# A new step table for the attention stage of a two-layer hybrid decoder on eight NeuronCores

## The chip, the cores and the metric

The kernel runs on the 8 NeuronCores of one Trainium2 chip. Each core works on one of the 8 batch rows and never talks to the others; the weights are the same for all. A core has TensorE (PE, matmuls), VectorE (DVE), ScalarE (ACT), GpSimd (POOL) and SyncE (SP, which here only issues DMAs). The metric is the device time of the slowest core in microseconds (us). The engines run their own instruction streams in program order and wait for each other by semaphores only.

## The reference

```python
for i in range(DEPTH):                       # DEPTH = 2, x is (8, 2048, 1024)
    h = rms_norm(x, pre_mix_norm[i])
    z = h @ w_in[i]                          # 1024 -> 2560, split over four groups
    out_a = rms_norm(merge_heads(moba_attention(qa, ka, va)), ...)   # 4 heads of 64, rotary,
                                             # own block + top-3 earlier blocks of 256 keys
    out_b = rms_norm(spatial_gating(z_b, ...), ...)                  # gMLP, chunks of 128
    out_c = rms_norm(conformer_conv(z_c, ...), ...)                  # GLU, conv 31, LayerNorm, swish, 1x1
    out_d = merge_heads(rms_norm(diff_attention(q1, q2, k1, k2, vd, lam)) * (1 - lam_init))
    y = concat([out_a, out_b, out_c, out_d]) @ w_out[i]
    x = x + rms_norm(y, post_mix_norm[i])
    u = causal_dwconv(rms_norm(x, pre_ffn_norm[i]) @ w_up[i], ...)   # 1024 -> 5632, width 3
    x = x + rms_norm((gelu(g) * val) @ w_down[i], post_ffn_norm[i])
    x = x + sigmoid(rms_norm(x, pe_gate_norm[i]) @ w_pe_gate[i]) * (p[i] @ w_pe_proj[i])
```

## The kernel before

Activations lie transposed (features on the 128 partitions, positions along the row), in 4 tiles of 512 positions. A layer has three parts: an early part (input norms, the first K, Q, V projections, the gMLP and GLU projections), the attention stage, and a dense part (output projection, feed-forward, gate). The change touches the attention stage alone, which runs once in each of the two layers by the same table.

The table is `MIXER_ORDER`, a text of 904 words. `mixer_order()` keeps a list of steps for each word and, going through the text, takes the next step of that word's list; the result is one list of steps, `REST`. Every engine goes through this same list (`pe_token`, `act_token`, `dve_token`, `pool_token`) and issues what it has to do for each step. So the place of a word in the table sets the place of its work in the queues of all engines at once, and only in relation to the work of the same engine; between the engines semaphores decide.

The attention runs in four phases: (a, heads 0 and 1), (d, heads 0 and 1), (a, 2 and 3), (d, 2 and 3), where a is the block-sparse and d the differential attention. A phase has 4 units of a or 8 of d, one for each tile of 512 queries (d: and head); a unit has one step for each 128 keys up to the diagonal, 240 in all. The words are:

- `S`: scores of one key step on PE into one of two pairs of PSUM banks (L844, on the diagonal also a mask matmul L846), then the exponential on ACT into one of four tiles `P` (L1126). `V`: the product with V on PE (L863).
- `E`: DVE copies a unit's sums out of PSUM into the only tile `ocp` (L1474). `F1`: ACT takes their reciprocal by Ln and Exp into `lnd` (L1134 to L1140). `F2`: DVE multiplies, for a into `catT` (two instructions, L1482), for d into `ocp` (L1485) and `ods` (L1492).
- `p0` and `proj`: the two halves of a K or Q projection on PE (L781), then ACT copies it to `zb` (L1106) and DVE multiplies by the cosine table `rope` (L1399, tile `t`). `rot`: a rotation matmul on PE (L790), the sine product on DVE (L1405, tile `t`), the sum on POOL (L1716 for a, L1727 for d). `v0` and `vp`: the V projection (L803) and its copy by DVE (L1419). `qm`: DVE makes four masked copies of a Q tile of d (L1465). `km`, `gm`, `gt`: the means of the key blocks (L1425) and the choice of blocks.
- `diag`: DVE builds four (at last three) of the 31 diagonal matrices of the convolution (L1519). `dc`: convolution matmuls (L913), after the last of a tile a DVE copy (L1580). `l0` to `l5`, `lq`, `pw`, `pw2`: LayerNorm, swish and the 1x1 product of the conformer group; of these `l2` has POOL products `yn` (L1793), `l3` DVE's L1607.
- `nqX`, `nsX`, `noX`: the three parts of the output norm of group X: squares on POOL (L1736), sums on PE and Ln and Exp on ACT (L762, L1077, L1079), the product on DVE (L1361).
- `pc`: POOL issues one DMA that casts a block of the dense part's weights to bf16 in HBM (L1742, L1744). `ld`: POOL issues one load of a weight block (L1686); it waits until the block's slot is free.

The fillers (`p0`, `rot`, `v0`, `ns`, `dc` and so on) share two PSUM banks, taken in turn by `ring_fill`; a bank is taken again only when ACT or DVE has emptied it. The table `rope` holds the cosine and sine for a or d and is loaded anew by SP (L1896) at each change of phase, as soon as DVE has done the last `rot` of the phase before.

Of the kernel before, what the change touches and what calls it, by code (L numbers as in the profile page):

```python
# [25 lines left out]


MIXER_ORDER = """
S gm0 mm S p0 S proj S V pc nqb mm S rot S V V gt0 V S p0 pc E proj V F1 S diag nqb gm0 V p0 proj nsb S F2 S p0 rot V proj V ld V rot
S v0 nqb vp gt0 diag nob S V V nsb S rot V S nsb E v0 nob V S vp F1 diag v0 S vp V diag F2 nqb ld S v0 S V S pc pc nsb V nob vp diag S pc diag V V  # L30
S p0 E S proj S diag V S V nob V S V S V V p0 diag S proj S V V F1 rot F2 p0 S V V S rot proj V qm S V S p0 S V V qm S S pc proj pc S V S V rot V
S ld V S V rot S V E qm S V S V dc pc S dc F1 V dc F2 V qm dc pc S S pc V V S dc S nqd0 V S V E V F1 dc V dc qm F2 S S dc E p0 qm S proj p0 F1 V
S rot F2 V proj V S S V rot S p0 proj S nsd0 V V S rot S V V E p0 proj v0 S nod0 F1 vp pc v0 S rot vp V F2 S V v0 km pc S S V V V E S V qm S vp V V S
S qm v0 F1 vp V S nqd0 S p0 F2 proj V S V V pc S V rot S nsd0 ld V V S p0 V S proj S V S p0 proj nod0 rot S E S V p0 ld V V S proj dc F1 V dc rot pc
S pc V F2 ld pc S V dc dc S V rot S dc S V V S gm1 dc S V V V S S gt1 dc S dc S V V V pc S dc dc E gm1 V V F1 S S V dc gt1 dc S S V F2 dc S dc V S
S V nsd0 dc V dc V S V S E dc S V S V V S V nqd0 dc pc S V V S F2 pc dc V S S dc nod0 F1 dc S V V dc S dc diag S V S V V S S V S V pc S V dc S V S V V
S S V pc V S S V V S V p0 S E proj nqd0 F1 V pc V S V F2 p0 S proj S V rot S p0 S E proj V V rot F2 p0 F1 proj S nqa rot S V V diag S V nsd0 v0
S V rot vp S nod0 S pc V ld V nsa v0 S V E S vp pc V diag F1 noa S v0 vp S v0 V nqa S S V F2 V ld nsa S vp V S V V diag diag S S V V S diag V V E S p0
S proj noa S p0 pc proj pc V rot F1 V V F2 diag nqa rot S V S qm p0 S proj S V nsa V S S diag V p0 V qm S proj S V S pc rot rot V S noa V
S pc V V ld V S S E V S qm V S dc F1 S V V qm F2 V E S qm V S qm nqa dc S dc F1 S F2 nsa pc V dc V V S pc S V dc S F1 S dc dc E S V V F2 dc V  # L40
S nqd1 pc V S E V S nsd1 V S dc S V V l0 noa S pc lq dc l1 V F2 F1 S V S l2 dc S V S V nqd1 nod1 V dc S V lq l3 S V V S l4 E S qm F1
S V l4b dc qm V dc F2 S V dc dc l5 S V S V S V dc l4c nsd1 S V S l0 dc V l1 nod1 S V l2 pc V S pw dc S S V V dc S pc V nqc F1 V E S dc l3 dc pw2 dc l4
S S dc V S V V l4b S l4c dc l0 S F2 pc V S lq nsc V dc V S S V V l1 noc pc S l5 S l2 E dc V pw S V dc S dc pw2 nqd1 F1 V V V S S S V l3 V nqc pc l4
S lq dc l4b nsd1 V dc F2 V S S nsc dc l5 S noc l4c S l0 l1 V S V V V S nod1 V S V pw V l2 S V nqc S l3 E S V S pw2 S l4 F2 noc pc V F1 S V V S l4b V
S nsc V l4c V V S S S pc V S pw l5 V S S pw2 V S V S V V E S F2 V V pc nsc nqc V F1
"""


# [1998 lines left out]
```

## Time and profile before

| | us |
|---|---|
| median of 3 runs | 2269.53 (2269.18 to 2278.13) |
| profiled execution, its own time | 2270.82 |
| its span (first to last instruction, core 0, the slowest) | 2269.3 |
| spans of the 8 cores | 2255.8 to 2269.3 |
| attention stage of layer 0 | 131.8 to 504, 372.2 |
| attention stage of layer 1 | 1247 to 1617, 370.0 |

All views are of core 0 unless said. The page gives the share of each engine in the span. The view of stretches gives busy time in a window. The list of waits adds up, for each pair of lines, how long an engine stood before the one until the other was done. The timeline gives single instructions with the idle time before them in brackets and what ended it. A matmul's length in the timeline is from its start to its last result; the next one starts before that.

### The profile page before, as it was taken

What the parts mean: (1) busy time and instruction counts of PE and PEld (TensorE: products, weight loads), DVE (VectorE), ACT (ScalarE), POOL (GpSimd) and SP (SyncE); (2) the same over time, 40 slices, a digit from 0 to 9 for tenths busy, and PEclk for the clock granted to TensorE, in tenths of its full rate; (3) what the DMA queues carried; (4) which work ended last, traced back from release to release, by engine and by line L of the source; (5) the groups of instructions that cost most, each with busy time, mean ns of one, the idle gap of its engine ahead of it and who ended that gap; (6) DMA issues with size and microseconds to landing.
All of it is one profiled execution on the core that took longest, in us unless ns stands there. A gap on an engine that the chain in (4) does not pass through costs nothing.

```text
span 2269.3 us, 40628 instructions; the slowest of 8 cores (2255.8 to 2269.3 us)
## 1 busy us (share of the span) xinstructions
PE 2112.6 (93%) x11344; PEld 991.3 (44%) x11344; DVE 1404.5 (62%) x2121; ACT 1418.7 (63%) x2238; POOL 968.3 (43%) x979
## 2 busy tenths in 40 slices
PE   5999999989999999999889999989899999999998
PEld 2544545434344344444345554544344434444443
DVE  5675636655867837475676763565468586474746
ACT  5757788986645637273454878889767373463623
POOL 4452513436645507162616433234377173351622
PEclk9999999999999999999999999999999999999999
DMA  8527455621464354443543357473214645444326
GB/s 203 123 36 103 73 73 107 96 90 49 140 179 141 128 178 140 145 143 111 156 143 62 59 89 98 70 131 81 88 54 141 180 135 165 148 138 149 130 88 197
DMA packets 68674, 270.12 MB, mean 119 GB/s; under 512 B 8336, under 2 KB 10128, under 8 KB 64816
## 3 DMA queue, kind: packets, MB, share of 16 engines
q1 hardware_dynamic: 55456, 210.30, 28.6%
q0 software_dynamic: 13008, 57.22, 17.3%
q8 instruction: 107, 1.75, 0.3%
q14 instruction: 103, 0.84, 0.1%
HBM read 305.83 MB, written 57.67 MB: 160 GB/s over the span
## 4 chain that ended last, share of the span: by engine, by line
PE 60%; issue 10%; POOL 9%; DVE 8%; ACT 6%; DMA 5%; SPq 0%; DVEq 0%; POOLq 0%; ACTq 0%
PE psp L1033 13%; PE psp L1043 11%; PE psp L844 6%; PE psp L863 6%; PE psp L1022 4%; PE psp L781 4%; PE psp L913 4%; POOL yt L1807 4%; POOL fT L1820 3%; PE psp L766 3%; PE psp L1054 2%; DVE tap L1641 2%; PE psp L803 2%; DMA wdns<-wdn_s 2%; DMA xst<-xT 1%
## 5 line engine op out<-in xcount | busy, mean ns | idle before, releaser
L1033 PE MATMUL psp<-hT_sb,wups 128*128 128x512 bf16 x2816 | 627.7, 379 | 21.4 <-DVE tap L1643 14.9
L1126 ACT ACTIVATE P<-psp 128x1024 bf16<-128x1024 f32 x480 | 413.3, 891 | 93.7 <-PE psp L846 47.5
L1033 PEld LDWEIGHTS psp<-hT_sb,wups 128*128 128x128 bf16 x2816 | 270.3, 98 | 363.3 <-issue 48.5
L1043 PE MATMUL psp<-fT,wdns 128*128 128x512 bf16 x1408 | 314.5, 379 | 8.7 <-DMA wdns<-wdn_s 5.1
L1641 DVE SCALAR_TENSOR_TENSOR tap<-psp,pv_sb,tap 128x511 f32<-128x511 f32 x352 | 262.5, 746 | 78.2 <-ACT tap L1341 66.4
L1341 ACT ACTIVATE tap<-psp,pv_sb 128x512 f32<-128x512 f32 x352 | 268.7, 774 | 36.6 <-PE psp L1033 34.2
L1643 DVE SCALAR_TENSOR_TENSOR tap<-psp,pv_sb,tap 128x510 f32<-128x510 f32 x352 | 263.5, 749 | 38.4 <-DVE tap L1641 2.3
L1267 ACT ACTIVATE sq<-psp 128x512 bf16<-128x512 f32 x128 | 76.3, 596 | 289.7 <-PE psp L1043 254.5
L1820 POOL TENSOR_TENSOR fT<-tap 128x512 bf16<-128x512 f32 x176 | 226.0, 1286 | 54.2 <-ACT tap L1346 51.4
L1633 DVE TENSOR_SCALAR yt<-psp,pv_sb 128x512 f32<-128x512 f32 x96 | 72.0, 750 | 273.8 <-ACT sq L1267 273.8
L1807 POOL TENSOR_TENSOR yt<-yt,rsY 128x512 f32<-128x512 f32 x128 | 170.1, 1334 | 116.3 <-ACT rsY L1272 116.3
L1840 POOL TENSOR_TENSOR tap<-tap,corr 128x4 f32<-128x4 f32 x132 | 34.9, 264 | 428.4 <-DVE tap L1643 428.4
L1043 PEld LDWEIGHTS psp<-fT,wdns 128*128 128x128 bf16 x1408 | 136.5, 98 | 178.9 <-issue 17.4
L844 PE MATMUL psp<-Qm,Kd 128*128 128x512 bf16 (+3 forms) x640 | 172.5, 349 | 16.5 <-ACT P L1126 15.0
L863 PE MATMUL psp<-P,vD 128*128 128x512 bf16 (+3 forms) x640 | 159.1, 350 | 10.8 <-DVE ocp L1474 7.6
L1812 POOL TENSOR_TENSOR x<-x,yt 128x512 f32<-128x512 f32 x104 | 139.5, 1342 | 17.9 <-POOL yt L1807 8.7
L1346 ACT ACTIVATE tap<-tap 128x512 f32<-128x512 f32 x176 | 110.4, 629 | 51.7 <-POOL tap L1840 51.5
L1054 PE MATMUL psp<-hT_sb,wgs 128*128 128x512 bf16 x512 | 124.3, 385 | 17.4 <-DMA wgs<-wgt_s 7.4
L781 PE MATMUL psp<-hT_sb,ws 128*128 128x512 bf16 x512 | 131.1, 390 | 9.0 <-DVE t L1405 3.9
L1627 DVE SCALAR_TENSOR_TENSOR hT_sb<-x,pv_sb,rsX 128x512 bf16<-128x512 f32 x160 | 132.8, 864 | 2.3 <-ACT rsX L1272 2.3
L913 PE MATMUL psp<-ybuf,diag 128*128 128x512 bf16 x496 | 126.1, 379 | 0.1
L1340 ACT ACTIVATE halo<-psp 128x2 f32<-128x2 f32 x264 | 45.4, 172 | 116.8 <-PE psp L1033 108.0
(187 smaller groups left out, 3099.0 us busy)
## 6 DMA issues: line engine op xcount, KB each, us to landing
wups<-wup_s SPq DMA_DIRECT2D x176, 512.0 KB, 3.3
wdns<-wdn_s SPq DMA_DIRECT2D x64, 704.0 KB, 4.6
wup_s<-w_up POOLq DMA_DIRECT2D x44, 512.0 KB, 13.6
wgs<-wgt_s SPq DMA_DIRECT2D x32, 512.0 KB, 5.0
wdn_s<-w_down POOLq DMA_DIRECT2D x16, 704.0 KB, 11.9
ws<-w_in POOLq DMA_DIRECT2D x40, 256.0 KB, 6.9
xst<-xT SPq DMA_DIRECT2D x16, 512.0 KB, 12.4
x<-xT SPq DMA_DIRECT2D x4, 2048.0 KB, 7.8
```

Of the source, the lines that this page charges most:

```text
L781: i = e.matmul(PS.of("proj", *key), lhsT=W(g, c, kind)[:, kc, :], rhs=hT[:, kc, sl(t)], start=kc == 0, stop=kc == 7)
L844: i = e.matmul(pair[:, m, c0:512], lhsT=keys[:, kt * 128:(kt + 1) * 128], rhs=q[:, c0:512], start=True, stop=jd < 0)
L863: i = e.matmul(PS.of("O", l, *unit, m)[:, c0:512], lhsT=v_and_ones(g, kt, m if g == "a" else hh), rhs=p_slot(st)[:, m, c0:512], start=kt = ...
L913: i = e.matmul(bank, lhsT=diag[:, k, :], rhs=ybuf[cc][:, o:o + TW], start=k == 0, stop=k == 30)
L1033: i = e.matmul(pair[:, gi, :], lhsT=wups[n % 3][:, kc, gi, :], rhs=hT[:, kc, sl(t)], start=kc == 0, stop=kc == 7)
L1043: i = e.matmul(bank, lhsT=wdns[n % 2][:, j, :], rhs=fT[:, j, :], start=j == 0, stop=j == NJ - 1)
L1126: e.activation(out=p_slot(st)[:, :, c0:512], in_=PS.of("s", l, *st)[:, :, c0:512], func=AF.Exp, scale=0.125 if st[0] == "a" else DSCALE).t ...
L1341: e.activation(out=tap[TAP_AT[key]][:, gi, :], in_=ps, func=AF.Identity, scale=fcw[:, l, jj, 2:3], bias=fcb[:, l, jj:jj + 1]).then_inc(*ut ...
L1641: e.scalar_tensor_tensor(out=tp[:, gi, 1:512], in0=ps[:, 0:511], scalar=fcw[:, l, jj, 1:2], in1=tp[:, gi, 1:512], op0=ALU.mult, op1=ALU.ad ...
L1643: e.scalar_tensor_tensor(out=tp[:, gi, 2:512], in0=ps[:, 0:510], scalar=fcw[:, l, jj, 0:1], in1=tp[:, gi, 2:512], op0=ALU.mult, op1=ALU.ad ...
L1807: e.tensor_tensor(out=yc, in0=yc, in1=rsY, op=ALU.mult).then_inc(*ymul.tick(l, grp, t, c))
L1820: e.tensor_tensor(out=fT[:, j, :], in0=tp[:, 0, :], in1=tp[:, 1, :], op=ALU.mult).then_inc(*fmul.tick(l, t, j))
```

## The change

Only the table is another one. It has the same 904 words, each kind as often as before, so the same instructions run on every engine, with the same shapes; only their order in the queues differs. The diff's first line of each side, of 17:

```diff
 MIXER_ORDER = """
-S gm0 mm S p0 S proj S V pc nqb mm S rot S V V gt0 V S p0 pc E proj V F1 S diag nqb gm0 V p0 proj nsb S F2 S p0 rot V proj V ld V rot
+S pc gm0 mm S p0 S proj S V nqb mm S rot S V V pc E gt0 S p0 proj gm0 nqb F2 F1 S V p0 proj diag V nsb diag S rot S p0 proj V rot S v0 S V vp pc gt0
```

What it does to the queues is shown at three places, in rows of the form line, instruction, written tile, read tiles, size and count.

First place, VectorE, phase (a, 0), from the first V copy of the differential group (tile `vD`) on. `t_1<-psp` (L1405) is the sine product of the last K tile, the L1361 rows are `nob`. Before:

```order
 L1412 MEMSET vD 128x16x64
 L1419 CAST vD<-psp 128x4x2x64
 L1519 TENSOR_SCALAR diag<-cmat_sb,pv_sb 128x128 x4
 L1361 SCALAR_TENSOR_TENSOR catT<-catT,pv_sb,rsY 128x512 x2
 L1405 TENSOR_TENSOR t_1<-psp,rope 128x512
 L1474 COPY ocp<-psp 128x512 x2
 L1361 SCALAR_TENSOR_TENSOR catT<-catT,pv_sb,rsX 128x512 x2
 L1419 CAST vD<-psp 128x4x2x64
 L1519 TENSOR_SCALAR diag<-cmat_sb,pv_sb 128x128 x4
 L1419 CAST vD<-psp 128x4x2x64
```

And now:

```order
 L1412 MEMSET vD 128x16x64
 L1419 CAST vD<-psp 128x4x2x64
 L1361 SCALAR_TENSOR_TENSOR catT<-catT,pv_sb,rsY 128x512 x2
 L1405 TENSOR_TENSOR t_1<-psp,rope 128x512
 L1519 TENSOR_SCALAR diag<-cmat_sb,pv_sb 128x128 x4
 L1474 COPY ocp<-psp 128x512 x2
 L1419 CAST vD<-psp 128x4x2x64
 L1519 TENSOR_SCALAR diag<-cmat_sb,pv_sb 128x128 x12
 L1419 CAST vD<-psp 128x4x2x64
```

A group of four `diag` no longer stands before the sine product, the second `nob` no longer before the second V copy, and twelve `diag` instead of four stand before the third V copy.

Second place, GpSimd, at the end of the Q projections of (d, 0), after which `rope` is loaded for (a, 1). `Qd` are the sums of the four Q tiles, `wup_s` a `pc`, `ws` an `ld`. Before:

```order
 L1727 TENSOR_TENSOR Qd<-t_0 128x512
 L1727 TENSOR_TENSOR Qd<-t_1 128x512
 L1742 DMA wup_s<-w_up 16x16384 x2
 L1727 TENSOR_TENSOR Qd<-t_0 128x512
 L1686 DMA ws<-w_out 128x1024
 L1727 TENSOR_TENSOR Qd<-t_1 128x512
 L1742 DMA wup_s<-w_up 16x16384 x3
 L1736 TENSOR_TENSOR sq<-ods 128x512
```

And now:

```order
 L1727 TENSOR_TENSOR Qd<-t_0 128x512
 L1727 TENSOR_TENSOR Qd<-t_1 128x512
 L1742 DMA wup_s<-w_up 16x16384
 L1686 DMA ws<-w_out 128x1024
 L1742 DMA wup_s<-w_up 16x16384
 L1686 DMA ws<-w_out 128x1024
 L1742 DMA wup_s<-w_up 16x16384
 L1727 TENSOR_TENSOR Qd<-t_0 128x512
 L1727 TENSOR_TENSOR Qd<-t_1 128x512
 L1742 DMA wup_s<-w_up 16x16384
 L1736 TENSOR_TENSOR sq<-ods 128x512
```

One cast DMA instead of three follows the last sum; before it stand three instead of two, and one more weight load.

Third place, VectorE, start of the K projections of (d, 1). L1482 is `F2` of the first unit of (a, 1). Before:

```order
 L1399 TENSOR_TENSOR t_0<-zb,rope 128x512
 L1405 TENSOR_TENSOR t_1<-psp,rope 128x512
 L1482 TENSOR_TENSOR catT<-ocp,lnd 64x512 x2
 L1399 TENSOR_TENSOR t_1<-zb,rope 128x512
 L1405 TENSOR_TENSOR t_0<-psp,rope 128x512
 L1519 TENSOR_SCALAR diag<-cmat_sb,pv_sb 128x128 x4
 L1405 TENSOR_TENSOR t_1<-psp,rope 128x512
 L1419 CAST vD<-psp 128x4x2x64
```

And now:

```order
 L1399 TENSOR_TENSOR t_0<-zb,rope 128x512
 L1405 TENSOR_TENSOR t_1<-psp,rope 128x512
 L1399 TENSOR_TENSOR t_1<-zb,rope 128x512
 L1405 TENSOR_TENSOR t_0<-psp,rope 128x512
 L1519 TENSOR_SCALAR diag<-cmat_sb,pv_sb 128x128 x4
 L1482 TENSOR_TENSOR catT<-ocp,lnd 64x512 x2
 L1405 TENSOR_TENSOR t_1<-psp,rope 128x512
 L1419 CAST vD<-psp 128x4x2x64
```

`F2` now stands behind the products of the fourth and third K tile, not before them. At the same place GpSimd's queue had `nqa` of the first tile, then the sum of the third K tile; now both `nqa` of the first and the second tile stand before that sum:

```order
 L1727 TENSOR_TENSOR Kd<-t_0 128x512
 L1727 TENSOR_TENSOR Kd<-t_1 128x512
 L1736 TENSOR_TENSOR sq<-catT 128x512 x4
 L1727 TENSOR_TENSOR Kd<-t_0 128x512
 L1742 DMA wup_s<-w_up 16x16384 x2
 L1727 TENSOR_TENSOR Kd<-t_1 128x512
```

The sum of the third K tile (second `Kd<-t_0`) now waits, through the squares ahead of it, for `F2` of the second unit of (a, 1).

## Rows read from the trace of the kernel before

**Rows 1.** The page, part 1: busy us, share of the span, instructions.

```profile
PE 2112.6 (93%) x11344; PEld 991.3 (44%) x11344; DVE 1404.5 (62%) x2121; ACT 1418.7 (63%) x2238; POOL 968.3 (43%) x979
```

**Rows 2.** Stretches, both attention stages: length, busy us of each engine, clock, DMA.

```profile
131.80:504.00 372.20, 342.53 (x2127) 172.13 (x2127) 213.90 (x379) 304.08 (x384) 137.39 (x135) 0.99 0.49 81
...
1247.00:1617.00 370.00, 342.12 (x2139) 172.34 (x2138) 218.63 (x382) 304.63 (x384) 139.74 (x138) 0.99 0.49 82
```

**Rows 3.** PE's waits, 130 to 500: us in total, times, longest.

```profile
PE psp L844 <- ACT P L1126: 8.5, 18, 1.7
PE psp L863 <- DVE ocp L1474: 4.0, 6, 2.3
PE psp L781 <- DVE t L1405: 3.9, 1, 3.9
```

**Rows 4.** The chain that ended last: four matmuls of 512 columns in a row.

```profile
172.68 0.86 PE psp L781 x4
```

**Rows 5.** Timeline: start, us, instruction, idle before; last K tile of (d, 0).

```profile
156.69 2.02 DVE L1519 TENSOR_SCALAR diag<-cmat_sb,pv_sb 128x128 bf16<-128x128 bf16 x4
...
158.64 1.40 DVE L1361 SCALAR_TENSOR_TENSOR catT<-catT,pv_sb,rsY 128x512 bf16<-128x512 bf16 x2
...
159.97 0.68 DVE L1405 TENSOR_TENSOR t<-psp,rope 128x512 f32<-128x512 f32 x1
...
161.00 1.05 PE L803 MATMUL psp<-ws,hT_sb 128*128 128x128 bf16 x16 [1.48 <-DVE t L1405]
```

**Rows 6.** Stretch of 5 us behind it: length, busy of PE, PEld, DVE, ACT, POOL.

```profile
160.00:165.00 5.00, 4.00 (x55) 3.36 (x56) 5.00 (x9) 3.92 (x7) 4.17 (x3) 1.00 0.02 5
```

**Rows 7.** L1519 in the first attention stage: ns min/median/max.

```profile
L1519 DVE TENSOR_SCALAR diag<-cmat_sb,pv_sb x62: 240/248/1307, 146.2 to 375.8; 128x128 bf16<-128x128 bf16 x62
```

**Rows 8.** Timeline of all engines: the second load of rope.

```profile
197.04 0.32 SPq L1896 DMA_DIRECT2D rope<-rope_s  x1
...
198.34 1.58 POOL L1742 DMA_DIRECT2D wup_s<-w_up  x3
```

**Rows 9.** Timeline of all engines: who had waited for it.

```profile
220.89 0.69 DVE L1399 TENSOR_TENSOR t<-zb,rope 128x512 f32<-128x512 bf16 x1 [7.21 <-DMA rope<-rope_s]
...
222.63 1.44 PE L781 MATMUL psp<-hT_sb,ws 128*128 128x512 bf16 x3 [3.94 <-DVE t L1405]
```

**Rows 10.** The load in layer 0.

```profile
DMA to landing us min/median/max: 23.7/23.7/23.7
```

**Rows 11.** The same load in layer 1.

```profile
DMA to landing us min/median/max: 17.2/17.2/17.2
```

**Rows 12.** Stretches: the clock (third number from the end) after that wait.

```profile
220.00:224.00 4.00, 1.37 (x4) 0.57 (x5) 2.91 (x4) 0.00 (x0) 0.00 (x0) 0.76 0.00 0
224.00:228.00 4.00, 4.00 (x20) 1.70 (x19) 1.65 (x3) 1.78 (x4) 3.29 (x3) 0.81 0.00 0
```

**Rows 13.** Timeline: F2 of the first unit of (a, 1) and what follows.

```profile
335.85 3.04 DVE L1482 TENSOR_TENSOR catT<-ocp,lnd 64x512 bf16<-64x512 f32 x2 [0.36 <-ACT lnd L1140]
...
336.86 1.49 POOL L1736 TENSOR_TENSOR sq<-catT 128x512 bf16<-128x512 bf16 x1
...
340.58 1.05 PE L803 MATMUL psp<-ws,hT_sb 128*128 128x128 bf16 x16 [1.32 <-DVE t L1405]
```

**Rows 14.** L1482 over the whole span: ns min/median/max.

```profile
L1482 DVE TENSOR_TENSOR catT<-ocp,lnd x32: 673/690/1742, 150.0 to 1501.4; 64x512 bf16<-64x512 f32 x32
```

**Rows 15.** Timeline: F2 of the third unit of (a, 1), and PE.

```profile
368.28 2.87 DVE L1482 TENSOR_TENSOR catT<-ocp,lnd 64x512 bf16<-64x512 f32 x2 [0.60 <-ACT lnd L1140]
...
373.62 0.59 PE L762 MATMUL psp<-sq,cmat_sb 128*128 128x512 bf16 x2 [1.97 <-DVE t L1405]
```

**Rows 16.** Timeline: E of the next to last unit of (d, 1), and PE.

```profile
481.12 2.58 DVE L1607 TENSOR_SCALAR yn<-yn,pv_sb 128x512 f32<-128x512 f32 x2 [1.23 <-POOL yn L1793]
...
484.44 0.38 PE L863 MATMUL psp<-P,vD 128*128 128x512 bf16 x1 [2.33 <-DVE ocp L1474]
```

**Rows 17.** Stretch: the last 34 us of the stage.

```profile
470.00:504.00 34.00, 26.01 (x126) 10.77 (x126) 17.12 (x22) 29.27 (x36) 13.87 (x11) 0.95 0.17 63
```

More of the change, by code:

```diff
@@ L28 @@
 MIXER_ORDER = """
-S gm0 mm S p0 S proj S V pc nqb mm S rot S V V gt0 V S p0 pc E proj V F1 S diag nqb gm0 V p0 proj nsb S F2 S p0 rot V proj V ld V rot
-S v0 nqb vp gt0 diag nob S V V nsb S rot V S nsb E v0 nob V S vp F1 diag v0 S vp V diag F2 nqb ld S v0 S V S pc pc nsb V nob vp diag S pc diag V V
-S p0 E S proj S diag V S V nob V S V S V V p0 diag S proj S V V F1 rot F2 p0 S V V S rot proj V qm S V S p0 S V V qm S S pc proj pc S V S V rot V
-S ld V S V rot S V E qm S V S V dc pc S dc F1 V dc F2 V qm dc pc S S pc V V S dc S nqd0 V S V E V F1 dc V dc qm F2 S S dc E p0 qm S proj p0 F1 V
@@ L33 @@
[L33 to L44, printed above, removed]
@@ L45 @@
-S nsc V l4c V V S S S pc V S pw l5 V S S pw2 V S V S V V E S F2 V V pc nsc nqc V F1
+S pc gm0 mm S p0 S proj V S nqb mm S rot V S V V pc E gt0 S p0 proj gm0 nqb F2 F1 S V p0 proj diag V nsb diag S rot S p0 proj V rot S v0 S V vp pc gt0
+S nob V nsb nqb S V rot nqb V diag V E S v0 vp diag diag S diag v0 ld F1 vp diag nob F2 V V diag S V nsb v0 S S V vp S pc V nsb V S nob nob S V p0 V
+S V S proj S V V pc E S p0 S V proj S p0 rot F1 V S V F2 qm S V rot V pc proj ld S V S qm pc p0 ld S V V S V S proj S V S V V qm S V S pc rot V rot
@@ new lines @@
+S V E S V V F2 S dc S dc V qm dc F1 E S S V qm S V qm F2 dc V S S dc F1 pc dc S V nqd0 V V dc dc S V S p0 E proj F1 p0 V rot V S V F2 proj S S rot p0
+S proj V S V nsd0 V S S rot V p0 ld E proj pc V S v0 F1 vp pc v0 vp S rot V S V V S v0 S F2 V S V km V S E S V V vp S pc F1 pc nqd0 v0 vp V S p0 V
+S F2 nod0 proj V S V S rot V S V nsd0 nod0 S p0 S proj V V S V S p0 proj S V rot S E V V qm p0 S proj pc S V V pc ld S rot dc dc dc V F1 S V
+S pc ld dc dc S V S gm1 qm F2 dc S V S V rot V dc S V S dc V S V V S dc gt1 S dc V E S V gm1 V F1 S S dc V dc gt1 V V S dc S dc S F2 pc nsd0 dc
@@ new lines @@
+S V dc V S pc nqd0 V E S V V S V S dc S V S V S dc diag V V S F1 dc dc V V F2 pc S dc S dc S dc S V V S V V S dc S pc V S V V S V pc S V S V
+S V V nod0 S S E p0 S V nqd0 V S proj p0 F1 F2 rot E S S V proj V V S S V p0 S proj rot F1 V V p0 proj nqa V S S nqa rot V pc diag nsd0 V F2 pc
+S v0 rot S vp S S V V V nsa v0 S nod0 pc S diag E vp F1 V noa v0 V diag diag S S F2 vp v0 S V ld vp S V S pc V V S V V E pc S nsa V S V V noa S ld p0
+S V proj S p0 S proj V rot V F1 S F2 p0 diag nqa V rot S V pc S diag proj qm S V S nsa qm V S V S p0 proj V pc S S V V S V S noa diag V qm V V S S V V
@@ new lines @@
+S E ld rot rot S V V V F1 S F2 pc E S dc S qm V S dc V F1 S S pc V qm nqa qm pc pc dc nsa V dc V S S dc V F2 V E F1 S dc S dc F2 V dc S E V S nqd1 V
+S nsd1 V V S l0 S V dc S dc F1 l1 V noa lq dc S S l2 F2 V V l3 V S S dc qm V S V nqd1 S qm S l4 V V dc S dc E F1 dc dc S lq l4b S V nod1 V dc S V V
+S F2 S V nsd1 S V V l0 l5 pc S dc nod1 V V l1 l4c S S l2 E nqc dc l3 S V V S V dc S dc pw lq V V F1 F2 S S dc l4 l5 dc l4b S pw2 dc pc V V V S l0
+S dc noc l4c V S S V nsc V S V dc S pc l1 S V S V l2 dc S pw nqc E S V pc dc dc nqd1 F1 V V S S V l3 pw2 V l4 S lq S V l4b dc S V F2 l5 nsc S noc V V
@@ L46 @@
+S nsd1 dc dc V l0 l4c S nod1 S V l1 S V S pc V pc l2 V S V S pw l3 S V S V S l4 E F1 pw2 noc pc S V l4b F2 pc V S S V l4c V S nsc V S V S V V S V
+S nqc pw V S pw2 S V V l5 S V E nqc S V nsc V F2 V F1
 """
```

## The prediction

> **What bounds the kernel now.** I read the page's first part first: TensorE is busy 93% of the span, no other engine over 63% [rows 1]. The stretches then show the two stages that the table orders: 372.2 us with 342.5 us of PE work, and 370.0 with 342.1 [rows 2]. The change leaves every instruction as it is, so the PE work stays and only the gaps can go: 29.7 + 27.9 = 57.6 us, or 2.5% of the span, is all that any order of the same steps could win. ScalarE, the next engine, is busy 304 us of each stage; VectorE with 214 and GpSimd with 137 have slack on the whole. So what counts is where a DVE or POOL step is late by itself. The list of PE's waits says which: 8.5 us in 18 pieces are scores that wait for ACT's exponential, the rest are waits for single DVE steps, of which the largest is 3.9 us in one piece [rows 3]. The timelines show the steps that cause them. In the last 34 us of the stage ACT is busy 29.3 and PE 26.0, so there the chain of exponentials is the limit and fillers no longer hide anything [rows 17].
>
> For short shifts I need a price of PE work: four matmuls of 512 columns take 0.86 us, 0.215 us each [rows 4].
>
> **The change part by part.** Whatever is said of one layer counts twice, since both layers run the same table; where the layers differ I say so.
>
> *Last K tile of (d, 0).* Before, DVE does four `diag` in 2.02 us and a `nob` product, and only then the sine product, done at 160.65; PE stands 1.48 us until it can take the PSUM bank for a V projection [rows 5]. The sine product now follows the first `nob`. It moves ahead by the `diag` group, 2.02 us, and so covers the 1.48. I have no row of layer 1 here and take the same: 2 x 1.48 = 3.0 us of gain. The bounds are 0 (a wait of the same size at the next bank) and 3.0. I take 3.0, since the whole wait is smaller than the work that goes from before it.
>
> *The `diag` groups behind it.* Twelve stand before the third V copy instead of four. Eight more cost DVE between 8 x 0.248 = 2.0 us, at the median, and 8 x 0.505 = 4.0 us, at the speed of the group of four above [rows 5, 7]. In their place the second `nob`, two of 0.70 us or 1.4 [rows 5], leaves, so the V copy comes 0.6 to 2.6 us later. DVE is busy 5.00 us of the 5 from 160 to 165 [rows 6], so there is no idle time to take it. What covers it are the score and V steps that stand between a V projection and the next taker of its bank, some six to eight matmuls or 1.3 to 1.7 us of PE work by [rows 4]. The cost is therefore 0 to 1.3 us a layer. I put it among the new waits below, and its larger form is a rival.
>
> *Second load of `rope`.* SP issues it at 197.04 and right after it POOL issues three cast DMAs [rows 8]; it lands after 23.7 us [rows 10]. DVE has then waited 7.21 us and PE 3.94 [rows 9], and PE's clock is 0.76 and 0.81 in the next 8 us [rows 12]. In layer 1 the same load lands in 17.2 us [rows 11], and if it had in layer 0, DVE's wait would shrink by 6.5 to 0.7 and PE's would be gone. The bounds are thus: nothing (the load competes with casts issued before it as well, and there are now three of them and one more weight load), and 3.94 plus the clock's share, 4.0 x (1 - 0.81) = 0.8 of the second stretch and 1.37 x (1 - 0.76) = 0.3 of the busy part of the first, together 5.0 us. One cast instead of three follows the load, three instead of two and a second weight load precede it. This is nearer to a partial relief than to layer 1's state; PE also gets to the waiting projection a little sooner by the steps' places, about four matmuls or 0.9 us. I take -2 us, once only, since layer 1 has no such wait to lose. It holds for core 0, the slowest, and the other cores bound what it is worth.
>
> *`F2` of the first unit of (a, 1).* Two L1482 take 3.04 us beside a square on POOL [rows 13]; the median of this form is 0.690, so a pair alone takes 1.38 [rows 14]. The V projection behind it waits 1.32 us. `F2` now stands behind the products of the fourth and third K tile, which are no longer late through it, so I count 2 x 1.32 = 2.6 us of gain, with bounds of 0 and 2.6. The price is on POOL: the sum of the third K tile now stands behind the squares for `F2` of the second unit. Three pieces of POOL's queue (sum, sum, casts) are held, and the two tiles `t` with them. The next to write `t` is the first Q product of the phase, which stands about 30 matmuls behind that `F2`, 6.5 us by [rows 4], while the sums take 1.3 us each; so this hold is covered at first, and costs one for one beyond that.
>
> *`F2` of the third unit.* Its neighbours are unchanged, a pair takes 2.87 us and PE waits 1.97 for the product behind it [rows 15]. The steps between the rotation and the waiting `nsa` shrink by about four matmuls, so the wait grows by up to 0.86 us [rows 4], or not at all if the pair runs free of the square; I take 0.5 in each layer, +1.
>
> *End of (d, 1).* `yn` of LayerNorm (L1607) takes 2.58 us after a wait of 1.23 for POOL, the copy of the unit's sums follows, and PE waits 2.33 [rows 16], in the stretch with nothing to hide it [rows 17]. POOL's half (`l2`) is now earlier in its queue by five to six matmuls, 1.2 us, so the copy should come about 1 us sooner. Bounds: 0 and 2 x 2.33 = 4.7. I take -2 for both layers.
>
> *Scores against exponentials.* The 8.5 us in 18 pieces [rows 3] come where two S steps stand close together; the new table has fewer of those. A gain of a quarter of it in each layer would be 4 us; since the exponentials are the limit at the end in any order I take half, -2, between 0 and -4.
>
> *New waits.* The table differs in all its 17 lines, and most waits of PE can't be told from the order alone: of the 29.7 us of gaps in layer 0 I can name the steps behind about half. A new table will have its own. Bounds: nothing, and all that the edits above win, 11.6 us; I take +5, a little under the middle, and put the `diag` groups in it.
>
> The sum against the profiled execution's own time of 2270.8 us: -3.0 - 2 - 2.6 + 1 - 2 - 2 + 5 = -5.6, or 2265.2. That execution is 1.3 us above the median of the runs, so against the median of 2269.5 it is 2263.9, rounded to 2264.
>
> *A rule against the rows.* The pair of L1482 took 3.04 us beside the square, 1.38 alone [rows 13, 14]. The Trainium skill, page "SBUF — State Buffer", section "Who interferes with whom", says that a VectorE operation that reads two operands from SBUF and a GpSimd operation that touches SBUF share one pair of ports under an exclusive lock, so that one of them stands until the other is through. By that rule, the trace agrees: the 1.66 us of excess is about the length of the 1.49 us square. By the rule a table that keeps the two apart would take off every such excess, not just those that I priced; this is the second rival.
>
> **The rivals.**
>
> 1. *The waits only move*: about 2270. PE's gaps come from the balance of ACT and PE, and the wait at one bank comes back at the next. For it: ACT's 304 of 372 us, and the many small pieces [rows 2, 3]. Against it: three of the largest pieces are single steps behind a DVE instruction that took twice its time. The terms named come to -11.6 + 1, and a give-back of 11 leaves no change.
>
> 2. *Contention goes as a whole*: about 2252. If every wait of PE for DVE that lies in these stages went, the three pieces of [rows 3, 5, 13] for ocp, `rope` and the V projections would give 4.0 + 3.9 + 1.48 + 1.32 = 10.7 us in layer 0, and in layer 1 without `rope` 6.8: 17.5 in all, 2269.5 - 17.5 = 2252. For it: the excess of the pairs is real. Against it: both tables have the same POOL and DVE work in the same phases, and a third of the pairs that I followed have the same neighbours as before.
>
> 3. *VectorE's early load decides*, on the slower side: about 2283. The mechanism is the two filler banks between 155 and 175 us. With DVE at 5.00 of 5 us [rows 6], each of the three V copies and the first `dc` that follow the `diag` groups are late by what was added: 2.6 us at the copies, and then the same again for each of the next two groups of four, 2.0 each, that now come ahead. That is 6.6 us a layer, 13.2 in both, on top of no gain elsewhere: 2269.5 + 13.2 = 2283. It decides as soon as the groups take the 2.02 us of [rows 5] rather than 4 x 0.248 = 1.0 [rows 7], since at 1.0 the cover of 1.3 to 1.7 us is enough. A clock below 1 behind such waits, as in [rows 12], would add to it.
>
> 4. *The new POOL place holds the K sums*: +2 to +6 a layer if `F2` of the second unit comes later than 6.5 us before the first Q product; about 2272. It is slower, but within what can be told.
>
> 5. *The table doesn't do what it says*: PE's gaps and the lengths of L1482 stay as they are. In time this is rival 1.
>
> **How the numbers follow.** Forecast (2259 to 2269): 0.45, 2264. Rivals 1 and 5: 0.18. Rival 2 (2248 to 2258): 0.18. Rival 3 (2279 to 2287): 0.12. Rival 4: 0.07. A range from 2252 to 2281 leaves out about half of rival 2 and half of rival 3, some 0.15 to 0.2. The forecast's own range is 2259 to 2269. 0.5% is 11.3 us, about what a measurement of this kernel can tell from no change: faster is below 2258.2, slower above 2280.9. Faster: rival 2 and the edge of the forecast (new waits of under 1 us instead of 5), with the unseen gain of spread exponentials, 0.27. Slower: rival 3 and a combination of 4 with no gain, 0.15. Same: 0.58.
>
> **What would show it in the profile after.** For the first place: no wait of PE for L1405 before a V projection near 161. For the `diag` groups: no wait of PE for `vD` or `psp` copies in 160 to 175, DVE's groups of four at 1.0 rather than 2.0 us. For `rope`: landing of the second load about 21 to 22 us and PE's wait near 2 us. For `F2`: the first pair of (a, 1) near 1.4 us, `nsa` of the third still waiting about 2 us. For the end: PE's last wait for `ocp` down from 2.33 to about 1.3. For the whole: each stage shorter by 2 to 4 us with the same PE busy time. The forecast is wrong if the S pieces change by more than 4 us a layer in either direction, if a wait of over 3 us appears that the old table doesn't have, or if the stages are equal and the difference is in the dense part, whose first weights are loaded by the `ld` steps that moved.

## The result and the profile after

| | before | after |
|---|---|---|
| median, us | 2270.36 (4 runs) | 2246.64 (4 runs) |
| ratio, 95% interval | | 0.9894 (0.9868 to 0.9920) |
| span of the slowest core | 2269.3 (core 0) | 2243.8 (core 3) |
| spans of the 8 cores | 2255.8 to 2269.3 | 2235.1 to 2243.8 |

The time was forecast as 2264 in a range of 2252 to 2281; it is 17 us below the forecast and outside of the range. The direction was right, the size four times too small: 24 us instead of 6. One of the four executions after took 2478 us, with one die at a lower clock (0.86), and the ratios, here and below, rest on executions without such a die. A gain in us behind a ratio is its share of 2270.

The page's first part and the stretches of the two attention stages of the kernel after (core 3; length, then busy us of PE, weight loads, DVE, ACT, POOL, then clock), which answer to [rows 1, 2]:

```profile
PE 2111.9 (94%) x11344; PEld 994.0 (44%) x11344; DVE 1393.2 (62%) x2121; ACT 1420.0 (63%) x2238; POOL 957.0 (43%) x979
```

```profile
133.70:491.00 357.30, 340.25 (x2132) 172.05 (x2133) 210.82 (x380) 305.55 (x385) 132.40 (x136) 1.00 0.52 85
1236.20:1593.70 357.50, 340.61 (x2139) 172.26 (x2134) 213.24 (x382) 305.08 (x385) 133.94 (x138) 1.00 0.48 85
```

The stages are 357 us long, not 372 and 370, 27 us less in both. PE's idle time went from 29.7 + 27.9 to 17.1 + 16.9 us, which is 23.6 of them; the rest is PE's busy time, 2 us less in each for the same matmuls, of which fewer ran at the lower clock (the granted clock is 1.00 and was 0.99). The parts outside the stages gained nothing. These rows compare core 0 with core 3; on core 3 of the kernel before, too, both stages are some 12 us longer than here. DVE's busy time fell only from 213.9 and 218.6 to 210.8 and 213.2, and POOL's from 137.4 and 139.7 to 132.4 and 133.9. The time in which both engines are busy in the two stages fell from 138 to 125 us, so they still run beside each other for more than half of POOL's work.

PE's waits in the first stage, of the kernel before (core 0, beside [rows 3]) and of the kernel after (us in total, times, longest):

```profile
PE psp L803 <- DVE t L1405: 2.8, 2, 1.5
PE psp L762 <- DVE t L1405: 2.0, 1, 2.0
PE psp L863 <- ACT P L1126: 1.5, 2, 1.0
PE psp L790 <- DVE vA L1419: 1.2, 1, 1.2
```

```profile
PE psp L844 <- ACT P L1126: 5.9, 10, 2.1
PE psp L863 <- DVE ocp L1474: 3.8, 8, 1.2
PE psp L844 <- DVE lnd L1574: 1.5, 1, 1.5
PE psp L790 <- ACT zb L1106: 1.5, 2, 1.3
PE psp L803 <- DVE vD L1419: 1.2, 1, 1.2
```

The three lines for the tile `t` are gone (3.9, 2.8 and, for the sums of `nsa`, 2.0 us). `vD` is new, and `zb` grew from 0.5 to 1.5. Over both layers the waits that a DVE step ended went from 31 to 14 us and those that ACT ended from 20 to 15.

The place where the mechanism of the forecast failed is `F2` of the third unit of (a, 1). The kernel after, timeline (start, length, instruction, idle before), to hold against [rows 15]:

```profile
356.39 1.03 PE L781 MATMUL psp<-hT_sb,ws 128*128 128x512 bf16 x4
...
357.69 0.38 PE L790 MATMUL psp<-zb,cmat_sb 128*128 128x512 bf16 x1
357.98 2.88 DVE L1482 TENSOR_TENSOR catT<-ocp,lnd 64x512 bf16<-64x512 f32 x2 [0.59 <-ACT lnd L1140]
358.83 1.48 POOL L1736 TENSOR_TENSOR sq<-catT 128x512 bf16<-128x512 bf16 x1
359.47 1.02 PE L781 MATMUL psp<-hT_sb,ws 128*128 128x512 bf16 x4
...
360.70 0.59 ACT L1106 ACTIVATE zb<-psp 128x512 bf16<-128x512 f32 x1
360.88 1.59 DVE L1519 TENSOR_SCALAR diag<-cmat_sb,pv_sb 128x128 bf16<-128x128 bf16 x4
...
362.24 0.38 PE L762 MATMUL psp<-sq,cmat_sb 128*128 128x512 bf16 x1 [0.24 <-POOL sq L1736]
362.39 0.68 DVE L1405 TENSOR_TENSOR t<-psp,rope 128x512 f32<-128x512 f32 x1
```

The pair of L1482 takes 2.88 us, as before, and the four `diag` behind it take 1.59, as before. The sine product comes 4.4 us after the start of the pair, as before. Yet PE does not wait for it: the second of the sums of `nsa` (L762) starts at 362.24, ahead of the sine product. They no longer use the bank that this product frees. Fillers take the two banks in turn, so each waits until the bank of the last filler but one is empty. In the old table the order on PE was rotation of Q tile 1, `p0` of Q tile 2, `nsa`: `nsa` takes the rotation's bank. In the new one it is `p0` (356.39), rotation (357.69), `proj` into the bank of `p0` (359.47), `nsa`: `nsa` takes that bank, which ACT had emptied into `zb` (360.70). The prediction counts matmuls between the two steps and does not look whose bank it is.

### The profile page after: what moved, and what is told of

The parts are those of the page before. It is cut to its first block, busy times and chain, and to the rows that moved or that the text cites. A ratio compares the mean times of both kernels' runs of the same rounds, so it can differ in the third digit from the quotient of the medians.

```text
span 2243.8 us, 40628 instructions; the slowest of 8 cores (2235.1 to 2243.8 us)
## 1 busy us (share of the span) xinstructions
PE 2111.9 (94%) x11344; PEld 994.0 (44%) x11344; DVE 1393.2 (62%) x2121; ACT 1420.0 (63%) x2238; POOL 957.0 (43%) x979
## 3 DMA queue, kind: packets, MB, share of 16 engines
q8 instruction: 107, 1.75, 0.3%
## 4 chain that ended last, share of the span: by engine, by line
PE 65%; issue 10%; POOL 8%; DVE 8%; ACT 6%; DMA 3%; POOLq 0%; DVEq 0%; ACTq 0%; SPq 0%
PE psp L1033 14%; PE psp L1043 12%; PE psp L844 7%; PE psp L863 7%; PE psp L781 4%; PE psp L913 4%; PE psp L1022 4%; POOL yt L1807 4%; PE psp L766 3%; POOL fT L1820 3%; PE psp L1054 2%; DVE tap L1641 2%; PE psp L803 2%; DVE hT_sb L1627 1%; PE psp L874 1%
## 5 line engine op out<-in xcount | busy, mean ns | idle before, releaser
L1043 PEld LDWEIGHTS psp<-fT,wdns 128*128 128x128 bf16 x1408 | 136.5, 98 | 177.4 <-issue 16.7
L863 PE MATMUL psp<-P,vD 128*128 128x512 bf16 (+3 forms) x640 | 159.8, 350 | 5.0 <-DVE ocp L1474 4.9
```

The source lines that it names most:

```text
L863: i = e.matmul(PS.of("O", l, *unit, m)[:, c0:512], lhsT=v_and_ones(g, kt, m if g == "a" else hh), rhs=p_slot(st)[:, m, c0:512], start=kt = ...
L1043: i = e.matmul(bank, lhsT=wdns[n % 2][:, j, :], rhs=fT[:, j, :], start=j == 0, stop=j == NJ - 1)
```

## The experiments

The first seven ask where the gain is, and whether moves add. Theory A says that waits are local and their gains add, B that only the whole order helps, in the later runs because it keeps DVE apart from GpSimd, C that what counts is which step frees the bank that is taken next, D that moves give back what they win.

**Three single moves in the old table.** A `diag`, an `F2` and a `rot` (which lets `p0` go ahead of it) move:

```diff
-vp gt0 diag nob S V V nsb S rot V
+vp gt0 nob S V V nsb S rot diag V
-rot F2 p0 F1 proj S nqa rot S V V diag
+rot p0 F1 proj S nqa rot S V V diag F2
-diag nqa rot S V S qm p0 S proj
+diag nqa S V S qm p0 S rot proj
```

> The old table with three single moves: the first group of diag after the fourth K tile's rotation of (d, 0), F2 of the first unit of (a, 1) after the next group of diag, and the rotation of the second Q tile of (d, 1) behind the first half of the third one's projection. Theory A (a wait is made by what stands ahead of the one step that frees the filler bank, so single moves are enough and their gains add): the six waits of PE, 1.48 + 1.32 + 1.97 in layer 0 and 1.65 + 1.20 + 1.96 in layer 1, go, 9.6 us, about 2261. Theory B (the whole order matters; what a move wins is given back at the next bank, and VectorE's work beside GpSimd still takes double): under 3 us, 2268 to 2270, with new waits of 1 to 2 us right behind the old ones.

Measured: 0.9988 (0.9969 to 1.0006), 3 us. The timeline of core 0 at the first place:

```profile
161.42 2.58 DVE L1519 TENSOR_SCALAR diag<-cmat_sb,pv_sb 128x128 bf16<-128x128 bf16 x4
161.64 1.31 POOL L1727 TENSOR_TENSOR Kd<-t 128x512 bf16<-128x512 f32 x1 [1.29 <-DVE t L1405]
...
161.86 1.05 PE L803 MATMUL psp<-ws,hT_sb 128*128 128x128 bf16 x16 [0.64 <-DVE t L1405]
163.93 1.27 DVE L1474 COPY ocp<-psp 128x512 f32<-128x512 f32 x2
164.75 0.38 PE L863 MATMUL psp<-P,vA 128*128 128x512 bf16 x1 [1.84 <-DVE ocp L1474]
```

The wait of 1.48 us [rows 5] shrank to 0.64, and one of 1.84 us stands right behind it: the group now runs beside POOL's sum and the squares behind it, takes 2.58 us, and holds up the copy of the unit's sums. The clock over 160 to 170 is 0.83 there, where it was 1.00; the dip behind these waits shows on all eight cores. In the trace this one move loses. So it gives back what it wins, as theory B says, and the next kernel asks whether the others do.

**Two of the three**, without the `diag` move.

```diff
-rot F2 p0 F1 proj S nqa rot S V V diag
+rot p0 F1 proj S nqa rot S V V diag F2
-diag nqa rot S V S qm p0 S proj
+diag nqa S V S qm p0 S rot proj
```

> The old table with two of the three single moves: F2 of the first unit of (a, 1) behind the next diag group, and the rotation of the second Q tile of (d, 1) behind the first half of the next projection; the diag group of (d, 0) stays. Theory C (which step frees the bank that is taken next): in the three-move kernel these two took off 1.32 + 1.20 and 1.97 + 1.96 us and gave back some 0.7, and the clock dip of 3.4 us at half speed behind the second, 1.7 us, goes in both layers: 5.8 + 3.4 = 9.2 us, 2261. Theory D (moves give back what they win wherever they are made): as the three-move kernel, 3 us.

Measured: 0.9976 (0.9963 to 0.9989), 5.4 us. Between the two theories; its interval ends about 1 us short of theory C's 9.2. The two waits are gone in the trace of layer 0 (L803 for `t` is down from 2.8 us in two pieces to 1.5 in one, L762 for `t` is off the list), with 0.3 us of a new one for `Qd`.

**The same, and `nod0` moved.** On the way to a V copy stood an output product of the differential group, in the old table beside POOL's sums:

```diff
-proj v0 S nod0 F1 vp pc v0 S rot vp V
+proj v0 S F1 vp pc v0 S rot vp V
-nqd0 S p0 F2 proj
+nqd0 S p0 F2 nod0 proj
```

> The two moves, and the output product of the first differential tile (nod0, one L1361 that took 1.76 us beside GpSimd's sums, ahead of the V copy) moved behind F2 of the unit after next, where the new table has it. Theory C: PE's waits of 1.2 and 1.6 us for the copy into vA go on top of the two moves: 12 us in all, 2258.5. Theory D: no more than the two moves.

Measured: 0.9950 (0.9933 to 0.9966), 11.4 us, near theory C's 12. The timeline of the kernel before shows what went, the one of the experiment that PE's wait did not come back:

```profile
232.22 3.34 POOL L1716 TENSOR_TENSOR Kaug<-t 64x512 bf16<-64x512 f32 x2 [0.27 <-POOL Kaug L1716]
232.66 1.76 DVE L1361 SCALAR_TENSOR_TENSOR catT<-ods,lt,rsY 128x512 bf16<-128x512 f32 x1
234.35 0.68 DVE L1419 CAST vA<-psp 128x512 bf16<-128x512 f32 x1
...
235.28 0.38 PE L790 MATMUL psp<-zb,cmat_sb 128*128 128x512 bf16 x1 [1.21 <-DVE vA L1419]
```

```profile
231.38 0.69 DVE L1419 CAST vA<-psp 128x512 bf16<-128x512 f32 x1 [0.18 <-PE psp L803]
...
232.37 0.38 PE L790 MATMUL psp<-zb,cmat_sb 128*128 128x512 bf16 x1
```

A step of 1.76 us that nobody was waiting for stood ahead of one of 0.68 on which PE waited. The prediction had no term for it.

**GpSimd's DMA steps around the load of `rope`**: one `pc` and one `ld` earlier, two `pc` later, in the old table. The diff shows the first of these.

```diff
-S pc proj pc S V S V rot V S ld V S V rot
+S pc proj pc S V S V ld pc rot V S V S V rot
```

> The old table with only GpSimd's DMA steps around the second load of rope placed as in the new one: one weight load and one cast earlier, two casts later. Theory A (the casts issued behind the load hold it up): it lands in under 21 us instead of 23.7 on core 0 in layer 0, PE's 3.94 us wait and its clock dip of about 1 us go, core 0 shorter by 4 to 5 us, the other cores by less, so the slowest by about 3: 2267. Theory B (the landing is set by the traffic as a whole, on all cores): landing stays at 16 to 24 us over the cores and the time at 2270.

Measured: 0.9980 (0.9969 to 0.9992), 4.5 us. Over the eight cores the load landed after 16.0 to 20.3 us (kernel before: 16.7 to 23.7), on core 0 after 16.9. On core 6 it took 20.3, and DVE waited 3.8 us for it. PE had waited for this load on only three cores of the kernel before, those with 22.4 us or more (2.6 to 3.9 us of waits, with a clock dip behind each). The gain is one of the slowest landings, not of all of them; theory A by its time, its mechanism only in part.

**The new table for one half.** Steps up to the 120th score step from one table, the rest in the other's order (the diff is the table's text alone).

> The new table up to the 120th of the 240 score steps, from there the remaining steps in the old table's order. Theory A (gains are local and add): PE's gaps up to there are 13.0 + 8.5 us with the old table and 5.9 + 5.0 with the new one, so 10.6 us less: about 2259.5. Theory B (the two halves depend on each other, or the seam costs): less than 6 us or a loss, over 2264.

Measured: 0.9957 (0.9941 to 0.9974), 9.8 us.

> The old table up to the 120th score step, then the remaining steps in the new table's order. Theory A: gaps behind it are 16.8 + 17.9 us with the old and 11.7 + 9.4 with the new table, so 13.6 us less: about 2256.5, and both halves together make up the 24 us of the change. Theory B: the second half only pays behind the first, under 8 us, over 2262.

Measured: 0.9931 (0.9913 to 0.9949), 15.7 us. Both are within 3 us of theory A. Together 25.5, where the whole table gave 24 and, in a later timing (below), 20.4. Each half is known to about 4 us only; within that, the halves add.

**The new table from the 200th step on.**

> The old table up to the 200th of the 240 score steps, then the new one. Theory C: PE's gaps from there are 9.2 and 9.3 us with the old table and 6.9 and 6.6 with the new, 5 us less, the dip behind the wait near the end stays: 2265.5. Theory D: under 2 us, since ScalarE's exponentials set the end in any order.

Measured: 0.9971 (0.9954 to 0.9988), 6.6 us. The prediction gave the end of (d, 1) 2 us; the interval of this run goes from 3 to 10. The kernel after, at the copy of the next to last unit, against [rows 16]:

```profile
468.71 2.58 DVE L1607 TENSOR_SCALAR yn<-yn,pv_sb 128x512 f32<-128x512 f32 x2 [0.67 <-POOL yn L1793]
...
472.04 0.38 PE L863 MATMUL psp<-P,vD 128*128 128x512 bf16 x1 [0.85 <-DVE ocp L1474]
...
475.99 0.84 PE L844 MATMUL psp<-Qm,Kd 128*128 128x512 bf16 x2 [2.11 <-ACT P L1126]
```

L1607 is as long as before, 2.58 us; the wait behind it is 0.85 instead of 2.33, and the one for the exponentials is 2.11 where it was 1.75. The clock still falls: it is 0.57 from 476 to 480.

The next four ask whether keeping VectorE apart from GpSimd is what pays.

**Only GpSimd's queue exchanged.** POOL goes through its own list, all others through the table.

```diff
-                for tok in BODY:
-                    pool_token(e, l, tok)
+                for tok in FIRST + POOL_REST:
+                    pool_token(e, l, tok)
```

> PE, ACT and DVE go through the old table, GpSimd alone through the new one. Theory B (what pays is that VectorE's steps no longer run beside GpSimd's): some of the 24 us comes with GpSimd's order alone, 5 us or more, 2265 or less, and DVE's busy time in the stages falls from 213.9 and 218.6 us toward the new table's. Theory C (what pays is where DVE's and PE's own steps stand: which step frees the bank that is taken next): no gain, and a loss of 0 to 10 us where GpSimd's sums and squares now come later than the old DVE and PE order wants them: 2270 to 2280.

Measured: 0.9998 (0.9986 to 1.0010), no change. Theory C.

> PE, ACT and DVE go through the new table, GpSimd alone through the old one. Theory B: most of the 24 us is lost, 2260 or more. Theory C: most is kept, less than 10 us lost through GpSimd's steps that come late for the new order: 2246 to 2256.

Measured: 0.9934 (0.9921 to 0.9948), 15.0 us. The new table as a whole gave 24 in the first timing and 20.4 in a later one (below). With GpSimd's order alone nothing is won; without it 5 to 9 us of the gain are missing (each figure to about 5 us either way), so it matters only together with the new order of the others. Theory C, with most of the loss that it allowed.

**Short squares**, on 16 columns. Both kernels leave out the squares of the other 496 columns, except for the first five of a layer and the last. Beside the contention this takes away the squares' own length, so it does not price contention alone.

```diff
-                e.tensor_tensor(out=sq_slot(*key), in0=src, in1=src, op=ALU.mult)
+                w = slice(0, 512 if SQ_AT[key] % (len(SQS) // 2) < 5 or key[1:] == ("d1", NT - 1, 0) else 16)
+                e.tensor_tensor(out=sq_slot(*key)[:, w], in0=src[:, w], in1=src[:, w], op=ALU.mult)
```

> The old table; GpSimd's squares for the output norms (L1736) work on 16 instead of 512 columns, all but the first five of a layer and the last, which leaves their values out. It prices what these 1.0 to 1.5 us instructions cost by standing beside VectorE's and by their own length. Theory B: the pairs of L1482 of 3.04 and 2.87 us fall to 1.4, the waits of 1.3 and 2.0 us behind them go, and with the clock dips behind the longer one 8 to 12 us in all: 2258 to 2262. Theory C: the same two pairs, but the waits only shrink by the 1.5 us each, 5 us: 2265.

Measured: 0.9964 (0.9950 to 0.9977), 8.2 us, by its number theory B's, though the interval reaches down to C's 5. The pairs of L1482 took 2.23 and 2.14 us instead of 3.04 and 2.87, not 1.4 as expected: only the second instruction of a pair stands beside a square, the first beside one of POOL's sums (see below), and the sums stayed. PE's waits in the first stage (core 2) were:

```profile
PE psp L803 <- DVE t L1405: 1.2, 2, 0.7
...
PE psp L762 <- DVE t L1405: 0.4, 1, 0.4
```

The wait of `nsa` fell from 2.0 to 0.4 us and the two of the V projections from 2.8 to 1.2 us. So in the old table the squares do cost about what theory B says. Whether it is this cost that the new table removes, the same edit there tells.

> The new table with the same short squares. Theory B: the new table has already kept the two engines apart, so little is left to win, under 3 us: 2244 to 2247. Theory C: as much as with the old table.

Measured: 0.9866 (0.9850 to 0.9883), 30.4 us below the kernel before, and so 6 us below the new table by its first timing and 10 by the later one. Had the new table kept the engines apart, little would be left to win. What GpSimd's squares cost, contention and length together, is about the same with both tables, 8 and 6 to 10 us. L1482 over the span, in the kernel after and with short squares (ns min/median/max):

```profile
L1482 DVE TENSOR_TENSOR catT<-ocp,lnd x32: 672/687/2025, 148.0 to 1481.5; 64x512 bf16<-64x512 f32 x32
```

```profile
L1482 DVE TENSOR_TENSOR catT<-ocp,lnd x32: 673/689/1432, 145.4 to 1477.5; 64x512 bf16<-64x512 f32 x32
```

The longest L1482 of the new table is 2025 ns, against 1742 in the old one [rows 14]; all 32 together take 26.6 us, against 29.3. So this contention shrank by 3 us of the 7 that lie above 32 times the median, and did not go.

**The bank put back.** The new table, with the third `p0` of the Q projections behind the rotation of the second tile again. This changes PE's order alone.

```diff
-S F2 p0 diag nqa V rot S V
+S F2 diag nqa V rot p0 S V
```

> The new table with one word moved: the first half of the third Q projection of (d, 1) again behind the rotation of the second tile, as in the old one. Only PE's order changes by this; the queues of DVE, ACT and GpSimd stay the same. Theory C (the sums of nsa wait for the step that frees the bank before last, which is then the sine product behind F2 and a diag group, and no longer ScalarE's copy): PE's 2 us wait is back in both layers with the dips of 1.7 us behind it, 5 to 7.5 us more than the new table. Theory B (the wait had gone since VectorE's steps stand apart from GpSimd's): nothing, their queues being the same.

> The new table itself, in the same rounds as the two others: 0.9894 of the kernel before, 2246.

Measured: 0.9919 (0.9904 to 0.9934) with the bank put back, 0.9910 (0.9897 to 0.9923) for the new table in the same rounds. In time the two can't be told apart. The waits can. The experiment's timeline (core 2):

```profile
356.01 1.02 PE L781 MATMUL psp<-hT_sb,ws 128*128 128x512 bf16 x4 [0.54 <-DVE t L1405]
356.25 2.87 DVE L1482 TENSOR_TENSOR catT<-ocp,lnd 64x512 bf16<-64x512 f32 x2 [0.60 <-ACT lnd L1140]
...
360.66 0.68 DVE L1405 TENSOR_TENSOR t<-psp,rope 128x512 f32<-128x512 f32 x1
...
361.59 0.59 PE L762 MATMUL psp<-sq,cmat_sb 128*128 128x512 bf16 x2 [1.11 <-DVE t L1405]
```

With the queues of DVE and POOL untouched and L1482 as long as ever, the wait for the sine product is back: 1.11 us, and 0.54 in front of `p0`, 1.6 together. In layer 1 it is 1.0 and 0.5. Both waits are there on all eight cores, in both layers, and on none in the run of the new table beside it. That is the mechanism of theory C at less than its price: 3 us of waits, not 5 to 7.5, and no clock dip follows.

**The diag groups.** The new table with five groups taken from between the V copies and put behind the last one.

```diff
-v0 vp diag diag S diag v0 ld F1 vp diag nob F2 V V diag S V nsb v0
+v0 vp S v0 ld F1 vp nob F2 V V S V nsb v0
```

> The new table with its third to seventh diag groups moved from between the V copies of (d, 0) to behind the last one. If these groups are what makes PE wait for the V copy (1.24 us in each layer) and for ocp (0.5 and 0.8): 2.5 to 4 us less than the new table, 2243. If they only fill time that VectorE has anyway there (eight of them took 1.38 us): no change, 2246.

Measured: 0.9902 (0.9869 to 0.9935), the same as the new table by an interval that is too wide to tell 2.5 us. The trace tells more. The kernel after:

```profile
160.56 2.58 DVE L1519 TENSOR_SCALAR diag<-cmat_sb,pv_sb 128x128 bf16<-128x128 bf16 x4
...
163.89 0.38 PE L863 MATMUL psp<-P,vA 128*128 128x512 bf16 x1 [0.50 <-DVE ocp L1474]
...
164.86 2.03 DVE L1519 TENSOR_SCALAR diag<-cmat_sb,pv_sb 128x128 bf16<-128x128 bf16 x12
...
167.84 1.05 PE L803 MATMUL psp<-ws,hT_sb 128*128 128x128 bf16 x16 [1.24 <-DVE vD L1419]
```

Four of them took 2.58 us beside a POOL sum and squares, and then twelve took 2.03. The twelve cost PE 1.24 us at the next V projection, the four 0.50 at the unit's sums. PE's only wait for DVE in the same stretch (150 to 180) of the experiment, on its slowest core:

```profile
PE psp L863 <- DVE ocp L1474: 0.7, 2, 0.5
```

The wait for `vD` is gone, in layer 1 too; the one for `ocp`, whose group of four was not moved, stayed. So the twelve do cause the 1.24 us, 2.5 in both layers.

**Five places together.** The two moves, `nod0`, the DMA steps, and the new order from the 200th step on.

> The old table with the two moves, nod0 moved, GpSimd's DMA steps around the load of rope as in the new table, and the new table's order from the 200th score step on. If single places make up the gain and add: 11.3 (three places) + 4.5 (DMA steps) + 6.6 (end) = 22 us less than before, 2248, within 3 us of the new table. If the rest of the new table matters by itself: 2253 or more.

Measured: 0.9936 (0.9923 to 0.9948), 14.5 us, where the new table gave 20.4 in the same rounds. So the places do not make up the whole: they are some 70% of it, and by the middle of the intervals they add to less than the 22 us of their single results. In the traces the stages of the five-place kernel are 3 to 4 us longer than the new table's. Where the rest lies was not divided further, and stays open.

## Why the prediction was wrong, step by step

- **Last K tile of (d, 0), -3.0: wrong, it was about 0.** The wait for the sine product went, as forecast. What the prediction took for its bound of 0, a wait of the same size at the next bank, is what happened: 0.50 for `ocp` and 1.24 for `vD` in the kernel after, 1.84 in the experiment. It had reasoned that the wait was smaller than the work that left its way, but that work had to be done by an engine that was busy 5.00 of 5 us.
- **The `diag` groups: 0 to 1.3 us a layer.** The twelve cost 1.24, inside of it; with the 0.50 of the first four it is 1.74, and this ate the 1.48. Rival 3, at 2 us for each four, is refuted for the eight added: twelve took 2.03. The four that moved did take 2.58.
- **Second load of `rope`, -2: right in kind, too small.** The load was expected after 21 to 22 us and landed after 15.3 to 19.8 over the cores. On core 3 DVE waited 1.35 us for it and PE not at all, so the full 3.94 of core 0 went, and with it the clock dip; the largest wait of PE left on any core was 1.3 us, and 0.96 in a later execution. The DMA steps alone gave 4.5 us. In the kernel before five of the eight cores had no such wait of PE, core 3 among them; it counts because the slowest had it.
- **`F2` of the first unit, -2.6: held.** Its pair took 1.40 us in the kernel after, and PE had no wait for it in layer 0 and 0.3 us in layer 1. But the prediction misread the pair of before: it put the whole excess of 1.66 us down to the square. The first of its two instructions took 1.59 us and ran beside this sum, the second 1.45, beside the square:

```profile
335.63 1.27 POOL L1727 TENSOR_TENSOR Kd<-t 128x512 bf16<-128x512 f32 x1 [1.54 <-DVE t L1405]
```

- **`F2` of the third unit, +1: the step that failed.** It was -3.9, since two waits of 1.97 and 1.96 us vanished, and on core 0 a clock dip of 1.7 went behind one of them, -5.6 in all. From the 151st to the 161st exponential of a stage, the stretch around this place, the new table is 1.9 us faster on core 0 in layer 0 and 3.6 in layer 1. So this term alone missed by 6 to 7 of the 17 us. The prediction had found the neighbours on DVE unchanged, which they were, with the lengths of 2.88 and 1.59 us, and had not asked which bank the waiting `nsa` takes. Moving `p0` back brought the wait back, 3 us in both layers, without the dips; in time that run can't be told from the new table.
- **End of (d, 1), -2: about right at the copy** (2.33 to 0.85, 3.0 us in both layers), but the whole end gave 6.6, by an interval of 3 to 10.
- **Scores against exponentials, -2: too small.** 8.5 in 18 pieces became 5.9 in 10, and 8.0 in 17 became 6.1 in 10 in layer 1, so -4.5. The products with V (L863) lost their waits for `P` as well, 1.5 us in each layer, for which the sum had no term.
- **Not in the sum at all:** the V copies of (a, 1) behind `nod0`, 1.2 and 1.6 us by the lists of waits, and 6 us by the step from two to three places, a difference of two runs that is no surer than 5 us either way. It was under the waits that can't be told from the order alone, and it could have been named: it stands in the list as 1.2 us for `vA`.
- **The clock.** The prediction priced a dip only behind `rope`. On core 0 of the kernel before there was one more that the new table took away, in layer 1, behind the wait of 1.96 us; on the five cores without the dip at `rope` one stands behind the wait of 1.97 in layer 0. On no core of the kernel after is there a dip at this place. The two rows are layer 1 of before (core 0) and the same place of layer 1 after (core 3):

```profile
1484.00:1489.00 5.00, 5.00 (x16) 1.97 (x16) 2.79 (x7) 3.06 (x4) 2.38 (x2) 0.66 0.45 72
```

```profile
1463.00:1468.00 5.00, 4.85 (x22) 2.02 (x23) 4.94 (x10) 4.83 (x7) 3.07 (x3) 1.00 0.80 86
```

  0.66 over 5 us is 1.7 us lost to PE at its lower level. The dip near the end of each stage stayed. The trace does not tell what each such dip hangs on: the wait of 1.48 us had none behind it.
- **New waits, +5:** those that can be named in the kernel after are `zb` 1.4 more than before (two lines of the list), `vD` 1.2 and `catT` 1.1 in layer 0, and somewhat less in layer 1: about 7 in both. The term was too small as well, but the terms on the other side were missed by more.
- **Rival 2 came nearest in time** (2252, chance 0.18; it came to 2247), **and its mechanism did not happen.** Contention did not go: DVE's busy time fell by 3 and 5 us of the stage, L1482's total by 3, and short squares still brought 6 to 10 us with the new table. Its price left out the 1.97 us of `nsa`, too. The rule of the Trainium skill that the prediction weighed (page "SBUF — State Buffer", section "Who interferes with whom") speaks of a GpSimd instruction that reads SBUF, as the sums and squares here do. The trace agrees with it in both kernels: a pair beside a sum and a square took 2.87 and 2.88 us. It tells how long a step takes, not who waits for it: at that very place the excess stayed and PE's wait went.

## What to carry over

When a queue order is changed, read for each filler which buffer it takes and who empties that buffer; an order that hands the taker a buffer that is free early can win as much as one that makes the slow step faster (here the 2.0 us of `nsa` went to 0 by the first and to 0.4 by short squares). A wait that goes from one place has to be followed to the next user of the same engine: where that engine was busy all the time it came back, and where a step that nobody waited for stood ahead of one that was waited for, it did not. A table of places should be tested by halves before it is explained: two halves added here within their noise, while five places gave less together (14.5 us) than the sum of their single results (22).

## What the runs showed that I had not expected

A group of four `diag` took 2.58 us beside a sum and squares of GpSimd, and three times as many took 2.03 us soon afterwards: 645 against 169 ns each. And GpSimd's order, exchanged by itself, was worth nothing in the old table (0.9998) and 5 to 9 us in the new one.
